# Up projections as one 512-wide and one 256-wide product per weight slice, with the gate's convolution taps on ScalarE and GpSimd

## The diff under test

`a_hi` and `a_lo` become the two halves of one tensor `a_both`, so that a high weight slice multiplies both in one 512-wide product; the low slice multiplies `a_hi` alone and adds to the bank's first 256 columns. Each half of an up tile then needs a bank of its own, and VectorE adds the bank's two halves into `part_sum` in SBUF. This holds for up tiles 4 to 21 of layers 0 and 1 and 4 to 19 of layers 2 and 3. In layers 2 and 3 VectorE keeps the value's two taps, the gate's go to ScalarE (scaling) and GpSimd (adding), and the split of the tile three ahead is placed in two halves between these steps. GpSimd's additions of `neglog` (layer 2) are moved between the gates' taps.

```diff
+APART = 4
+def apart(l, j):
+    return APART <= j < (FT if l < 2 else FT - 2)
+def up_banks(l, j):
+    return [(l, "up", j, c) for c in range(2)] if apart(l, j) else [(l, "up", j)]
 def split_amid(l, j):
-    return l >= 2 and j == FT - 1
+    return l >= 2 and (j == FT - 1 or apart(l, j))
...
-        a_hi = sb("a_hi", [P, KT, S], F32R)
-        a_lo = sb("a_lo", [P, KT, S], F32R)
+        a_both = sb("a_both", [P, KT, 2, S], F32R)
+        a_hi, a_lo = a_both[:, :, 0, :], a_both[:, :, 1, :]
...
+            def channels_apart(b, key, c):
+                high, low = [part.rearrange("p (k c) -> p k c", k=KT)[:, :, c * P:(c + 1) * P]
+                             for part in weights(key)]
+                for k in range(KT):
+                    pe.matmul(b, high[:, k, :], a_both[:, k, :, :].rearrange("p i t -> p (i t)"),
+                              start=k == 0, stop=False)
+                    mm = pe.matmul(b[:, 0:S], low[:, k, :], a_hi[:, k, :], start=False, stop=k == KT - 1)
+                return mm
...
-                        if j >= HEAD:
+                        if apart(l, j):
+                            for c, key in enumerate(up_banks(l, j)):
+                                close_bank(channels_apart(open_bank(key), (l, f"up{j}"), c))
+                        elif j >= HEAD:
...
+            def conv_apart(l, j):
+                m = l - 2
+                act.wait_ge(h_done, l * FT + j - 1)
+                for c, dst in enumerate((cval[j % 2], cgate[j % 2])):
+                    wait_drained(act, up_banks(l, j)[c])
+                    ins = act.activation(dst, part_sum[c], ACT.Identity, scale=conv_col[:, m, c * FT + j, 2:3],
+                                         bias=conv_col[:, m, c * FT + j, 3:4])
+                    if c == 0:
+                        ins.then_inc(conv_in, 1)
+                for tap in (1, 0):
+                    act.activation(tap_out[tap][:, 2 - tap:], part_sum[1][:, 0:S - 2 + tap], ACT.Copy,
+                                   scale=conv_col[:, m, FT + j, tap:tap + 1]).then_inc(tap_done, 1)
+                split_half_behind(act, (l, f"up{j}"), split_high, 0)
+                act.wait_ge(gate_conv_done, gates_apart(l, j))
+                act.activation(gate_a[j % 2], cgate[j % 2], ACT.Silu).then_inc(silu_done, 1)
+                split_half_behind(act, (l, f"up{j}"), split_high, 1)
...
+                if apart(l, j):
+                    wait_drained(act, up_banks(l, j)[0])
+                    act.wait_ge(h_done, l * FT + j - 1)
+                    act.activation(gate_a[j % 2], part_sum[0], ACT.Silu).then_inc(act_gate, 1)
+                    return
...
+            def val_tap(l, j, tap):
+                lag, dst = 2 - tap, cval[j % 2]
+                return dve.scalar_tensor_tensor(dst[:, lag:], part_sum[0][:, 0:S - lag],
+                                                conv_col[:, l - 2, j, tap:tap + 1], dst[:, lag:],
+                                                ALU.mult, ALU.add)
...
+                if apart(l, j):
+                    for c, part in enumerate(up_banks(l, j)):
+                        wait_full(dve, part)
+                        dve.tensor_reduce(part_sum[c], bank_of(part).rearrange("p (i t) -> p t i", i=2), AX_X,
+                                          ALU.add).then_inc(*drained(part))
+                    if l < 2:
+                        dve.wait_ge(act_gate, l * FT + j + 1)
+                        wait_drained(dve, up_banks(l, j)[1])
+                        step(dve.tensor_tensor(full, gate_a[j % 2], part_sum[1], ALU.mult))
+                    else:
+                        dve.wait_ge(conv_in, (l - 2) * FT + j + 1)
+                        wait_drained(dve, up_banks(l, j)[0])
+                        step(val_tap(l, j, 1))
+                        val_tap(l, j, 0).then_inc(conv_done, 1)
+                        split_half_behind(dve, (l, f"up{j}"), split_low, 0)
+                        dve.wait_ge(conv_done, (l - 2) * FT + j + 1)
+                        dve.wait_ge(silu_done, (l - 2) * FT + j + 1)
+                        step(dve.tensor_tensor(full, gate_a[j % 2], cval[j % 2], ALU.mult))
...
                 dve.tensor_tensor(h_lo[:, j % HSLOTS, :], full, h_hi[:, j % HSLOTS, :].bitcast(F32),
                                   ALU.subtract).then_inc(h_done, 1)
+                if l >= 2 and apart(l, j):
+                    split_half_behind(dve, (l, f"up{j}"), split_low, 1)
...
+            def gate_taps(l, j):
+                dst = cgate[j % 2]
+                for i, tap in enumerate((1, 0)):
+                    pool.wait_ge(tap_done, 2 * gates_apart(l, j) - 1 + i)
+                    ins = pool.tensor_tensor(dst[:, 2 - tap:], dst[:, 2 - tap:], tap_out[tap][:, 2 - tap:], ALU.add)
+                    if i == 0:
+                        step(ins)
+                ins.then_inc(gate_conv_done, 1)
...
-            for h in range(16):
-                pool.wait_ge(h_done, 2 * FT + 4 + h)
-                ins = pool.tensor_tensor(bias_t[:, 8 + h, :], bias_t[:, 8 + h, :],
-                                         neglog, ALU.add)
+            for j in range(APART, FT - 2):
+                gate_taps(2, j)
+                ins = pool.tensor_tensor(bias_t[:, 4 + j, :], bias_t[:, 4 + j, :], neglog, ALU.add)
             ins.then_inc(bias_log, 1)
             next_gains(7, a["rms_g"][3])
+            for j in range(APART, FT - 2):
+                gate_taps(3, j)
```

More of the change, by code:

```diff
@@ L221, in bank_uses @@
         uses += behind_norm(mid, [(l, "head", j) for j in range(HEAD)], closing)
-        uses += [((l, "up", j), "N") for j in [HEAD] + list(range(HEAD)) + list(range(HEAD + 1, FT))]
+        uses += [(key, "N") for j in [HEAD] + list(range(HEAD)) + list(range(HEAD + 1, FT)) for key in up_banks(l, j)]
         if l < LAYERS - 1:
@@ L411, in build @@
         gain4 = arena[:, 5120:5120 + D]
+        tap_out = [arena[:, 10368 + c * S:10368 + (c + 1) * S] for c in range(2)]
+        part_sum = [arena[:, 9856 + c * S:9856 + (c + 1) * S] for c in range(2)]
         used[0] = 0
@@ L490, in build @@
         act_gate = sem("act_gate")
+        tap_done = sem("tap_done")
+        gate_conv_done = sem("gate_conv_done")
         conv_in = sem("conv_in")
@@ L539, in wait_used @@
             elif kind == "up":
-                wait_full(eng, (l, "up" if number >= HEAD else "head", number))
+                wait_full(eng, up_banks(l, number)[-1] if number >= HEAD else (l, "head", number))
             else:
@@ L632, in mixed_part, with gates_apart @@
             return high[:, 2 * r:2 * r + 2, :], low[:, 2 * r:2 * r + 2, :]
+        def gates_apart(l, j):
+            return (l - 2) * (FT - 2 - APART) + j - APART + 1
         def mix_no(l, r):
@@ L1315, in feed_forward @@
                         split_behind(act, (l, f"{kind}{j}"), split_high)
-            def up(l, j):
+            def conv_apart(l, j):
[14 more added lines that the diff above has]
+                split_half_behind(act, (l, f"up{j}"), split_high, 1)
+            def up(l, j):
+                if apart(l, j) and l >= 2:
+                    conv_apart(l, j)
+                    return
[3 more added lines that the diff above has]
+                    act.activation(gate_a[j % 2], part_sum[0], ACT.Silu).then_inc(act_gate, 1)
+                    return
                 key = (l, "up", j)
@@ L1754, in feed_forward @@
                         split_behind(dve, (l, f"{kind}{j}"), split_low)
+            def val_tap(l, j, tap):
[3 more added lines that the diff above has]
+                                                ALU.mult, ALU.add)
             def up(l, j):
                 key = (l, "up", j)
-                b = bank_of(key)
                 full = h_full[j % 2]
-                if l < 2:
+                b = None if apart(l, j) else bank_of(key)
+                if apart(l, j):
[16 more added lines that the diff above has]
+                        step(dve.tensor_tensor(full, gate_a[j % 2], cval[j % 2], ALU.mult))
+                elif l < 2:
                     dve.wait_ge(act_gate, l * FT + j + 1)
```

## What the kernel has to compute

```python
# layers 0 and 1
ffn = (jax.nn.silu(x @ w_ffn_gate[l]) * (x @ w_ffn_up[l])) @ w_ffn_down[l]

# layers 2 and 3
u = h @ w_up
up = jnp.pad(u, ((0, 0), (CONV_WIDTH - 1, 0), (0, 0)))
c = conv_b
for j in range(CONV_WIDTH):
    c = c + conv_w[j] * up[:, j:j + S]
val, gate = jnp.split(c, 2, axis=-1)
return (jax.nn.silu(gate) * val) @ w_down
```

## Baseline

| | before |
|---|---|
| time, median of 3 runs | 1410.5 us (1409.37 to 1412.93) |
| profiled execution: its own time, span | 1411.15 us, 1409.0 us |
| TensorE busy | 1357.0 us (96%), granted clock 0.990 |
| VectorE, ScalarE, GpSimd busy | 960.7 us (68%), 729.1 us (52%), 97.0 us (7%) |
| DMA | 233.24 MB, 166 GB/s |
| up tile, layer 3: convolution taps on VectorE (L1771) | 4 x 0.48 us |
| w_lo split, half a tile (L604), in layer 0's feed-forward | 1219 ns |
| GpSimd addition 128x256, no w_lo split beside it (L2083) | 732 ns |
| VectorE reduction of 128x240 to 128x16 (L1902) | 404 ns |

### Its profile

The page is one execution under the profiler, slowest core; times in us unless marked ns, Lnnn a source line. Parts: engine busy times, 40 slices in busy tenths (PEclk is TensorE's granted clock), DMA queues, the critical chain, the costliest instruction groups (busy, mean ns, idle before and its releaser), DMA issues.

```text
span 1409.0 us, 24784 instructions
## 1 busy us (share of the span) xinstructions
PE 1357.0 (96%) x10120; PEld 1252.5 (89%) x10120; DVE 960.7 (68%) x1624; ACT 729.1 (52%) x1216; POOL 97.0 (7%) x79
## 2 busy tenths in 40 slices
PE   9999899999999988999998999999999999999998
PEld 8997699999899867999988998889998998889997
DVE  5777775555759576655565786688777655687776
ACT  4855443334476644343355555654456555654554
POOL 0330000000005100000000011011110000000000
PEclk9999999999999999999999999999999999999999
DMA  8852255555443313655543434545555533545551
GB/s 315 289 187 72 90 171 189 179 186 187 157 189 121 123 58 150 224 194 180 180 149 135 151 120 150 168 150 183 191 195 174 200 105 136 195 161 198 181 180 60
DMA packets 38632, 233.24 MB, mean 166 GB/s; under 512 B 5016, under 2 KB 8808, under 8 KB 12152
## 3 DMA queue, kind: packets, MB, share of 16 engines
q1 hardware_dynamic: 36456, 224.18, 45.7%
q0 software_dynamic: 2064, 7.47, 1.6%
HBM read 230.55 MB, written 1.09 MB: 164 GB/s over the span
## 4 chain that ended last, share of the span: by engine, by line
PE 80%; DVE 11%; ACT 5%; issue 2%; DMA 1%; POOL 0%; DVEq 0%; SPq 0%; ACTq 0%
PE bank L777 19%; PE bank L778 19%; PE bank L779 19%; PE bank L785 4%; PE bank L786 4%; PE bank L789 4%; DVE w_lo L604 3%; PE bank L911 1%; ACT w_hi L594 1%; DVE arena L1771 1%; PE bank L1001 1%; PE bank L1036 1%; PE bank L1023 1%; DVE x L1720 1%; DVE res L1715 1%
## 5 line engine op out<-in xcount | busy, mean ns | idle before, releaser
L604 DVE TENSOR_TENSOR w_lo<-raw,w_hi 128x1024 fp32r<-128x1024 f32 x404 | 489.2, 1249 | 102.8 <-ACT w_hi L594 98.1
L777 PE MATMUL bank<-a_hi,w_hi 128*128 128x256 f32 x1856 | 529.9, 286 | 5.9 <-DVE w_lo L604 5.9
L778 PE MATMUL bank<-a_lo,w_hi 128*128 128x256 f32 x1856 | 526.5, 284 | 0.0
L779 PE MATMUL bank<-a_hi,w_lo 128*128 128x256 f32 x1856 | 526.4, 284 | 0.0
L594 ACT ACTIVATE w_hi<-raw 128x1024 fp32r<-128x1024 f32 x404 | 405.1, 1049 | 90.0 <-PE bank L779 59.0
L777 PEld LDWEIGHTS bank<-a_hi,w_hi 128*128 128x128 f32 x1856 | 357.2, 192 | 11.1 <-issue 8.6
L778 PEld LDWEIGHTS bank<-a_lo,w_hi 128*128 128x128 f32 x1856 | 357.3, 193 | 1.2
L779 PEld LDWEIGHTS bank<-a_hi,w_lo 128*128 128x128 f32 x1856 | 357.4, 193 | 0.0
L785 PE MATMUL bank<-w_hi,a_hi 128*128 128x256 f32 (+1 forms) x320 | 100.9, 336 | 7.6 <-ACT a_hi L620 3.2
L1771 DVE SCALAR_TENSOR_TENSOR arena<-bank,conv_col,arena 128x254 f32<-128x254 f32 (+1 forms) x176 | 76.6, 476 | 45.0 <-ACT arena L1329 43.3
L777 PE MATMUL bank<-w_hi,h_hi 128*128 128x512 f32 x264 | 102.9, 390 | 0.0
(11 more groups left out here) (274 smaller groups left out, 1892.4 us busy)
## 6 DMA issues: line engine op xcount, KB each, us to landing
raw<-in_stream SPq DMA_DIRECT2D x201, 1024.0 KB, 4.9
bias_t<-bias_rows SPq DMA_DIRECT2D x6, 512.0 KB, 7.1
heads_buf<-in_w SPq DMA_DIRECT2D x2, 1024.0 KB, 8.7
gains<-in_w SPq DMA_DIRECT2D x2, 1024.0 KB, 10.6
gains<-in_ln_g POOLq DMA_DIRECT2D x4, 512.0 KB, 4.2
gains<-in_ln_b POOLq DMA_DIRECT2D x4, 512.0 KB, 5.6
gains<-in_rms_g POOLq DMA_DIRECT2D x3, 512.0 KB, 4.3
res<-in_xT SPq DMA_DIRECT2D x4, 256.0 KB, 5.5
```

The source lines that it names most:

```text
L604: dve.tensor_tensor(w_lo[:, i % PARTS, half_tile(h)], raw[:, i % SLOTS, half_tile(h)], w_hi[:, i % PARTS, half_tile(h)].bitcast(F32), ALU. ...
L777: pe.matmul(out, lh, rh, start=first, stop=False)
L778: pe.matmul(out, lh, rl, start=False, stop=False)
L779: return pe.matmul(out, ll, rh, start=False, stop=last)
```

## Expected

TensorE was taken to bound the kernel: 14.5 us saved over 68 tiles, of which layers 2 and 3 lose about 3 us, gave 1399 us, between 1395 and 1407; faster 0.83, within 0.3% 0.09, slower 0.08.

## On the chip

The edit cost 0.56% of the run time.

The changed kernel takes 1417.6 us (median of 6 runs, 1415.24 to 1421.44) against 1410.3 us before (6 runs): ratio 1.0056, 95% interval 1.0044 to 1.0068. It is 7 us slower, where 11 us faster was forecast.

What follows compares the result with a forecast made beforehand.

Steps and rivals of the forecast that it cites:

- TensorE bounds the kernel where the change acts: Feed-forward stretches of layers 0 and 2: TensorE is busy 146.00 and 145.57 of 146.00 us, so it sets the time.
- A weight slice, one 512-wide and one 256-wide product, costs 0.227 + 0.120 us: Changed up tiles: a slice falls from 0.360 to 0.347 us, 0.21 us off 5.76 a tile, 14.5 us over 68 tiles.
- Two reductions fit into VectorE's time in layers 0 and 1: VectorE, busy 82.65 of 146 us there, can take 1.4 us a tile more; their 36 tiles keep 7.7 us.
- VectorE needs 7.1 to 7.6 us a tile in layers 2 and 3: Reductions 1.3, taps 0.9, waiting about 1.3, splits 2.4 to 2.9, product and hidden split 1.2 us a tile.
- The cost of the collision: GpSimd's 256-wide addition takes 0.73 us alone, 1.65 beside the weight split, which itself goes from 1219 to 1392 ns.
- VectorE falls up to 1 us behind in each of 8 rounds: Layers 2 and 3: rounds of 16.6 to 17.6 us against TensorE's 16.5; 4.5 us slack; about 3 of 6.8 us lost.
- The strongest way to the other side: Layers 2 and 3: two contended GpSimd additions (3.3 us) before each tile's SiLU, round 20 us, kernel near 1430 us.

## Review

### Why the prediction was wrong

The prediction took 14.5 us off TensorE, gave back 3 us in layers 2 and 3, and came to 1399 us; measured were 1417.6 us against 1410.3. Both terms were off. In layers 0 and 1 the feed-forwards became 1.74 us shorter each, and in layers 2 and 3, once the gate's taps were put back on VectorE and the additions of `neglog` in their old place, 1.53 and 1.40 us: 6.4 us in all, not 14.5. Compared with that, layers 2 and 3 as built took 10.99 and 2.73 us more: 13.7 us given back, not 3.

**Main cause: in layer 2 VectorE's serial chain takes 17.78 us a round, and TensorE waits for it.** A round is two up tiles and one down tile; TensorE needs 16.79 us for it after the change and needed 16.98 before. VectorE spends 7.75 us on each up tile, among it 1.28 us on the new reductions, 1.28 us idle until ScalarE, busy with the gate's scalings, has rounded half of the next weight tile to its high part (the half split), and 0.55 us because GpSimd's log-count addition (of `neglog`) runs beside its product (0.96 instead of 0.41 us). Layer 2's feed-forward grows by 9.46 us (167.72 to 177.18), which is more than the whole loss. Two runs show the terms; beside them the kernel before took 1409.4 us. With the log-count addition moved beside the reductions layer 2 takes 168.35 us and the kernel 1407.1. With the gate's taps back on VectorE and the log-count addition behind the hidden tile, as before the change, the wait is gone: layer 2 takes 166.19 us and the kernel 1403.1. That kernel keeps the products, the reductions and the halves of the split, so the reductions alone don't make the loss. What turned a gain into it is the way the gate's taps were handed over, with ScalarE's half split behind the scalings and the log-count addition behind the gate's additions. No run has both cures; each alone already brings layer 2's round to TensorE's 16.79 us. Nor was the half split tried ahead of the scalings, with the taps left on ScalarE and GpSimd.

Point by point:

- *TensorE bounds the kernel where the change acts.* Right for layer 0 (busy 146.00 of 146 us before and after), and layer 1 gained as much as layer 0; no longer true for layer 2 (137.30 of 146).
- *A weight slice, one 512-wide and one 256-wide product, costs 0.227 + 0.120 us, so a tile of 16 saves 0.21 us and the kernel 14.5.* The mechanism was right, the size less than half: 6.4 us. Wide and narrow products in turn take 0.353 us a slice, two up tiles 11.29 us instead of 11.51, and each down tile 0.03 us more, so layers 0 and 1 gained 1.74 us each, not 3.85. With the eight wide products of a half tile ahead of the eight narrow ones they gained 3.28 us each. The pitches were read from streams of one width and held there, but not in the steady alternating stream. That is not a rule of alternation: four tiles, each behind a wait of TensorE, alternated at 0.347 us. Why the others don't is open.
- *Two reductions fit into VectorE's time in layers 0 and 1.* Right: one took 687 ns in layer 0 against the estimated 690, and both layers kept their gain when they alone had the new products (1405.5 us, 3.9 under before).
- *VectorE needs 7.1 to 7.6 us a tile in layers 2 and 3, waiting 1.3 us for the half split.* The wait was 1.28 us. Layer 3 takes 7.2 us (two tiles and the down split 16.7 us, inside the forecast), layer 2 7.75 us, just beyond it. The cost of the collision was put on the weight split alone; it fell on the product, 0.55 us a tile.
- *VectorE falls up to 1 us behind in each of 8 rounds, two tiles of banks and weights give some 4.5 us of slack, and so layers 2 and 3 lose 3 us.* This step failed: they lost 13.7 us. In layer 2 the lag a round was right (17.76 against 16.79 us), but the slack was not there to take it up. The prediction counts no late entry into the stage, but in both layers VectorE enters about 2 us late: in layer 2 its first reduction starts at 932.13 us, behind weight splits that it still owed, when TensorE has been on the next tile since 930.09. Within a pair VectorE then loses 7.75 - 5.65 = 2.1 us on each tile, made good only in part at the down tile, so TensorE waits for it again in the second round, and once in each round after it. That these two used up the slack is read from the rows; no run changes one of them alone. In the kernel before, too, TensorE waited 1.4 us for VectorE at this layer's start, which the prediction left out.
- *The end of the stage* was not in the sum. In layer 3 VectorE's round (16.7 us) is just under TensorE's (16.79), so no up tile waits in the middle, but the lag is hardly made up. It comes due in the last three down tiles, where TensorE waits 1.35 and 1.19 us for their split. These 2.5 us are most of the 2.73 us that turn a gain of 1.40 us into the loss of 1.33. With the taps on VectorE its tile in layer 3 falls from 7.2 to 6.66 us, the lag is made up, and both waits are gone.
- *The strongest way to the other side, every tile waiting for two contended additions on GpSimd, near 1430 us.* Part of the loss came from GpSimd, but not that way: the gate's additions ran almost wholly while VectorE idled, 739 ns each, and ScalarE waited only 0.3 us a tile for them. The collision was with the log-count addition.

That the collision belongs to the two engines together shows in both their rows: 740 ns for the addition beside a reduction from PSUM, 1723 ns beside VectorE's split and product, which read two SBUF inputs, and the product longer too. In one tile the addition starts at 1007.21 us, beside a split, and takes 1.72 us: about the 1.05 us until the split gives way to the product at 1008.26, and then its own 0.74. The product ends at 1009.22, 0.29 us after the addition. The Trainium skill's page "SBUF — State Buffer", in the section "SBUF: two separate sides", describes a port pair that VectorE, with two SBUF inputs, and GpSimd, when it reads SBUF, take in turn for a whole instruction each; this trace agrees (1.72 us is close to 1.05 + 0.74).

### What to carry to other kernels

Work taken off a busy engine helps only if what that engine needs next does not queue behind the moved work: here 0.9 us of taps left VectorE and 1.28 us of waiting came in, because the receiving engine also prepares VectorE's next input. So sum the serial chain of the supplier, with its waits and collisions, over one round, and compare that with the bottleneck's round; a chain that is only just as fast does not make up a lag and pays it at the end of the stage, as layer 3 did with 2.5 us. When a saving rests on the pitch of one instruction, read that pitch from a stream with the same neighbours, or group like with like.

### What the hardware did that was not expected

- Alternating 512- and 256-wide products took 0.353 us a pair in the steady stream, eight of each in groups 0.226 + 0.119 = 0.345, with the same widths and operands. In four of 68 tiles, each behind a wait of TensorE, the alternating pairs took 0.347 us. The cause is open.
- GpSimd's addition of 128x256 took 740 ns or 1723 ns, and VectorE's product of 128x256 took 412 or 960 ns, when nothing was changed but where the addition stands against VectorE's operations.
